# Adding the two halves of a block on ScalarE and VectorE instead of on TensorE, in a weight-streaming decoder layer

## The chip, the cores and the metric

One Trainium2 chip, all 8 cores. The kernel is one program that runs on every core. The time is device time in microseconds (us) of the slowest core; lower is better.

## What is computed

One layer of a decoder over 256 tokens, with 16 meta tokens in front, all in 32-bit floats. Cut to what matters:

```
h   = RMSNorm(x)                                   # 272 x 2048
z   = h @ W_in                                     # split into GLA q, k, v, r, lr; MLA cq, ckv, kr; gates za, zb
y_a = GLA(q, k, v, r, lr) @ W_a                    # gated linear attention
y_b = MLA(cq, ckv, kr)    @ W_b                    # latent attention, 16 heads
x   = x + (sigmoid(za) * y_a + sigmoid(zb) * y_b) @ W_out
x   = x + (silu(h2 @ W_g) * (h2 @ W_u)) @ W_down   # h2 = RMSNorm(x), hidden 5632
```

## The kernel before

Each core has 64 tokens of its own (`T` = 64) and computes one half of the output columns for them. It streams all the weights from HBM itself, as 268 panels in a fixed order (`ORDER`): 255 of 128 x 2048 elements (1 MB), eight of 512 KB (`UK`), one of 640 KB (`LK`), and four last ones of 256 KB. SyncE issues one DMA for each into a ring of 7 buffers (`RAW`); the DMA of panel p waits until TensorE has used panel p-7 (semaphore `used`).

There are two kinds of panel. Panels `LK`, `C`, `K` and `UK` are multiplied for all 272 positions. Each of these is split beforehand, into a rounded part (ScalarE, L543) and a remainder (VectorE, L848), and multiplied as three products (L1085, L1086, L1090). The order in which ScalarE and VectorE do these splits among their other work is written out by hand: `split_to(p)` does all the splits up to panel p at that place.

All other panels are for the 64 own tokens (`own_panel`, L1106; for `UV` L1443). The tokens are stationary and the weights move, 512 columns at a time. Since 64 tokens fill only half of the columns of the array, the even rows of tiles of the contraction are summed in partitions 0 to 63 of PSUM and the odd ones in partitions 64 to 127 (`psum[d * T:(d + 1) * T, ...]`). Mostly 8 panels make a block of 1024 columns; there are 32 blocks that go on as follows, and a last one, `DN`, that has another way out. Blocks use PSUM banks 0, 1 and 2, 3 in turn.

When a block is done:
1. ScalarE copies it from PSUM to `zs` (`evac`, L556), 128 partitions x 1024, for some blocks with a scale per partition (`r1d` or `r2d`), and raises `evac`.
2. TensorE turns it (`turn`, L1119): eight matmuls with 128 columns of `zs` as the stationary operand and `fold` as the moving one. `fold` is two 64 x 64 identities one above the other, so that each matmul transposes and adds the two halves at once. The result, 128 x 512 in PSUM bank `TURN`, has features in partitions and tokens in the free dimension. (Block `CQ` is half as wide: four matmuls.)
3. ScalarE or VectorE takes the result out of bank `TURN` (`gate`, `queries`, `gla_out`, ... ) and raises `taken`.

`turn` stands one to several panels after the end of its block, at places written out by hand (`TURN_R` and others, and the `if j == ...` lines), so that TensorE has other panels while ScalarE copies. There is one `zs`: the copy of block n waits for `turned` of block n-1. In the blocks from `WB` on and in the feed-forward blocks `GU` the takers are on VectorE.

The lines that the change and the prediction speak of follow.

Of the kernel before, what the change touches and what calls it, by code (L numbers as in the profile page):

```python
# [33 lines left out]
ALU = mybir.AluOpType  # L34
# [6 lines left out]
T = 64  # L41
# [114 lines left out]
def build(nc, x_keys, x_own, lk, uk, last_panel, panels, w2, gains, consts, out):  # L156
    ctx = ExitStack()
    with ctx:
# [25 lines left out]
        zero = put("zero", [T, T])  # L184
        fold = put("fold", [P, T])
        unfold = put("unfold", [T, P])
# [18 lines left out]
        rs = put("rs", [P, PAIRS])  # L205
        zs = put("zs", [P, BLOCK])
        sr_at = top[0]
# [123 lines left out]
        def _(sp):  # L331
# [34 lines left out]
            sp.dma_start(w2s[ROPE:LK, :], w2).then_inc(s("w2_in"), 16)  # L366
            const(fold[:, :], "fold")
            const(dup[:, :, :], "dup")
# [157 lines left out]
        def _(act):  # L526
# [23 lines left out]
            def evac(n, scale=None, late=2, banks=2):  # L550
                split_to(END[n] + late)
                act.wait_ge(used, END[n] + 1)
                if n:
                    act.wait_ge(s("turned"), n)
                o = zs[:, 0:512 * banks].rearrange("p (b c) -> p b c", b=banks)
                A(o, psum[:, 2 * (n % 2):2 * (n % 2) + banks, :], ACT.Copy,  # L556
                  **({} if scale is None else {"scale": scale[:, :]})).then_inc(s("evac"), 1)

# [275 lines left out]
        def _(dve):  # L834
# [17 lines left out]
            def block_of(n, late=4):  # L852
                split_to(END[n] + late)
                dve.wait_ge(s("turned"), n + 1)
                return tiles(psum[:, TURN, :])

            dve.wait_ge(s("gain_in"), 16)
            for f in range(KT):
# [27 lines left out]
            for r in range(GT // 2):  # L886
                if r == 1:
                    split_to(AT["C", 1] + 2)
                    dve.wait_ge(s("ss_done"), 1)
                    latent_half(0)  # L890
                if r == 3:
                    split_to(AT["C", 3] + 2)
                    latent_half(1)
                    dve.wait_ge(s("kr_dup"), 1)
                    dve.wait_ge(s("cos2_in"), 16)
                    V.tensor_tensor(krc[:, :], cos2[:, :], psum[:, MISC, 0:S], ALU.mult).then_inc(s("krc_done"), 1)
                split_to(LOGITS[r] + 5)
                dve.wait_ge(s("gl_done"), r + 1)
                e = ke[:, 2 * r:2 * r + 2, :]
                g = gl[:, 2 * (r % 2):2 * (r % 2) + 2, :]  # L900
                link(V.scalar_tensor_tensor(e, e, 0.0, g, ALU.min, ALU.subtract))
                V.memset(g[:, :, T:T + 1], 0.0)
                for d in range(2):
                    V.tensor_tensor_scan(g[:, d, 0:T], ones_s[:, 0:T], e[:, d, 0:T], 0.0, ALU.mult, ALU.add)
                    V.tensor_tensor_scan(g[:, d, T + 1:S], ones_s[:, T + 1:S], e[:, d, T:S - 1], 0.0, ALU.mult,
                                         ALU.add).then_inc(s("decay"), 1)
# [15 lines left out]

            gla_keys(0)
            split_to(LAT_SUMS + 2)
            dve.wait_ge(s("rlat_done"), 1)
# [22 lines left out]

            dve.wait_ge(s("after_in"), 16)
            causal(0)  # L950
            gla_keys(1)
# [4 lines left out]
            for k in range(LT):  # L956
# [3 lines left out]
            causal(1)  # L960
            gla_keys(2)
            split_to(P_KB + 25)
            last_keys(1)
# [4 lines left out]
            V.tensor_tensor(ckvt_last[LAST_1, :], psum[LAST_0, MISC, :], ckvt_last[LAST_0, :].bitcast(F32),  # L968
                            ALU.subtract).then_inc(s("ckvt_lo"), 1)
            causal(3)  # L970

            def own_pos(table):
                return table[:, 0:T].unsqueeze(1).broadcast_to([P, PAIRS, T])

            for j in range(8):
                split_to(P_UQ + 6 + 2 * j)
                if j == 3:
# [6 lines left out]
                    for h in range(2):  # L984
                        half = slice(h * T, (h + 1) * T)
                        last = V.tensor_tensor(qrope[half, :, half], qc[half, :, :], qs[half, :, :], ALU.add)
                    last.then_inc(s("qrope_done"), 1)

            def gla_out(b):
# [29 lines left out]
            dve.wait_ge(s("rq_done"), 1)  # L1019
            for i in range(PAIRS):  # L1020
                split_to(SCORED[i] + 2)
                if i and i != 4:
# [8 lines left out]
            gla_out(1)  # L1031
            last_p(0)
            last_p(1)
            def gla_branch(b, late):
# [4 lines left out]

            gla_branch(0, 4)  # L1040
            gla_branch(1, 3)

            for b in range(2):
                n = B_WB + b
                o = block_of(n, 3)
                g, m = sb[:, 8 * b:8 * b + 8, :], sa[:, 8 * b:8 * b + 8, :]
# [3 lines left out]
            for b in range(2):  # L1050
                n = B_WO + b
                o = block_of(n, 3)
                x = x2[:, 8 * b:8 * b + 8, :]
# [4 lines left out]

            for b in range(N_FB):
                block_of(B_GU + b)  # L1060
                dve.wait_ge(s("sg_done"), b + 1)
# [10 lines left out]
        def _(pe):  # L1072
# [38 lines left out]
            def turn(n, cols=8):  # L1111
# [6 lines left out]
                for t in range(cols):  # L1118
                    last = M(psum[:, TURN, t * T:(t + 1) * T], zs[:, t * P:(t + 1) * P], fold[:, :], start=True, stop=True)  # L1119
                last.then_inc(s("turned"), 1)  # L1120
# [58 lines left out]
            for i in range(4):  # L1179
# [3 lines left out]
                if i == 3:  # L1183
                    pe.wait_ge(s("logits_out"), GT // 2)
                    rope_key(False)
                    pe.wait_ge(s("fold_in"), 16)
                    turn(B_Q)
# [428 lines left out]
```

## Time and profile before

| | |
|---|---|
| median of 3 runs | 874.14 us (873.8 to 897.8) |
| profiled execution | 872.77 us |
| its span, slowest core (core 6) | 871.0 us; all cores 863.1 to 871.0 |
| TensorE busy | 726.1 us (83%) |
| TensorE weight loads busy | 359.5 us (41%) |
| VectorE, ScalarE, GpSimd busy | 111.4, 168.2, 111.9 us |
| moved by DMA | 277.94 MB, mean 319 GB/s |

The span is the time from the first to the last instruction of the slowest core; the profiled execution was 1.8 us longer than that. PE is TensorE's matmul side and PEld its weight loads, which run beside it; DVE is VectorE, ACT ScalarE, POOL GpSimd, SP SyncE. A 32-bit matmul shows as two records, a transpose as one. The ends of matmuls are modelled, so that a busy PE need not be at its peak.

### The profile page before, as it was taken

The numbers are of one execution on the slowest core, as the hardware profiler recorded it, in microseconds if no ns is written. First come the engines' busy times: TensorE is split into PE (matmuls) and PEld (weight loads), VectorE is DVE, ScalarE is ACT, GpSimd is POOL, SyncE is SP. The second block draws the span as 40 slices with busy tenths as digits, with TensorE's granted clock in tenths as the row PEclk, the third lists the DMA queues.
The fourth block names the chain that finished last, engine by engine and source line by source line (L and its number), as shares of the span: only waits on it lengthen the run. The fifth ranks groups of instructions, "written<-read, shape, count | busy, mean of one in ns | idle before, by whom it ended". The sixth has DMA issues, their size and how long they took to land.

```text
span 871.0 us, 9043 instructions; the slowest of 8 cores (863.1 to 871.0 us)
## 1 busy us (share of the span) xinstructions
PE 726.1 (83%) x3948; PEld 359.5 (41%) x3948; DVE 111.4 (13%) x166; ACT 168.2 (19%) x274; POOL 111.9 (13%) x117
## 2 busy tenths in 40 slices
PE   3999999999999999999976668767666676776676
PEld 1677657665555565344622124222212222221231
DVE  0545431310101331200000000000000000000000
ACT  1545131343223443431100000100000000000000
POOL 2036200025001456400000000000000000000000
PEclk9999999999999999999999999999999999999999
DMA  8998899999979989999999999999999999999994
GB/s 226 318 333 296 268 328 327 307 307 320 348 275 283 318 281 325 329 342 336 336 333 339 339 338 329 337 341 337 340 331 340 337 339 330 339 337 339 326 342 168
DMA packets 40919, 277.94 MB, mean 319 GB/s; under 512 B 4960, under 2 KB 5728, under 8 KB 8208
## 3 DMA queue, kind: packets, MB, share of 16 engines
q1 hardware_dynamic: 40880, 277.37, 95.5%
q8 instruction: 31, 0.51, 0.2%
q14 instruction: 8, 0.07, 0.0%
HBM read 277.09 MB, written 0.26 MB: 318 GB/s over the span
## 4 chain that ended last, share of the span: by engine, by line
PE 55%; DMA 44%; SPq 0%; issue 0%; DVEq 0%; DVE 0%
DMA raw<-in_panels 43%; PE psum L1106 27%; PE psum L1119 5%; PE psum L1085 4%; PE psum L1090 4%; PE psum L1086 4%; DMA xs<-in_keys 2%; PE psum L1134 1%; PE psum L1443 1%; PE psum L1273 1%; PE psum L1222 1%; PE psum L1412 1%; PE psum L1351 1%; PE psum L1353 1%; PE psum L1153 1%; PE psum L1274 0%
## 5 line engine op out<-in xcount | busy, mean ns | idle before, releaser
L1106 PE MATMUL psum<-raw,xg 128*64 128x512 f32 x704 | 173.4, 614 | 82.2 <-DMA raw<-in_panels 80.9
L1106 PEld LDWEIGHTS psum<-raw,xg 128*64 128x64 f32 x704 | 45.3, 138 | 200.6 <-DMA raw<-in_panels 121.4
L1106 PE MATMUL psum<-raw,h_own 128*64 128x512 f32 x480 | 118.1, 622 | 10.4 <-DMA raw<-in_panels 10.4
L1119 PEld LDWEIGHTS psum<-fold,zs 128*128 128x128 f32 x504 | 58.8, 191 | 21.1 <-issue 21.0
L1119 PE MATMUL psum<-fold,zs 128*128 128x64 f32 x504 | 62.6, 277 | 0.0
L1106 PE MATMUL psum<-raw,a 128*64 128x512 f32 x168 | 41.9, 619 | 19.5 <-DMA raw<-in_panels 19.5
L1106 PEld LDWEIGHTS psum<-raw,h_own 128*64 128x64 f32 x480 | 31.2, 139 | 61.1 <-issue 57.7
L848 DVE TENSOR_TENSOR wlo<-raw,whi 128x2048 fp32r<-128x2048 f32 (+2 forms) x21 | 41.7, 1984 | 115.0 <-ACT whi L543 114.9
L1085 PE MATMUL psum<-h_hi,whi 128*128 128x272 f32 (+1 forms) x208 | 53.8, 294 | 0.0
L1086 PE MATMUL psum<-h_lo,whi 128*128 128x272 f32 (+1 forms) x208 | 52.5, 287 | 0.0
L556 ACT ACTIVATE zs<-psum,r2d 128x1024 f32<-128x1024 f32 x11 | 12.3, 1114 | 174.4 <-PE psum L1106 174.4
L1106 PE MATMUL psum<-raw,sa 128*64 128x512 f32 x128 | 32.4, 632 | 13.3 <-DMA raw<-in_panels 13.3
L1085 PEld LDWEIGHTS psum<-h_hi,whi 128*128 128x128 f32 (+1 forms) x208 | 38.4, 185 | 8.9 <-issue 7.2
L1062 DVE TENSOR_TENSOR a<-psum,sg 128x256 f32<-128x256 f32 x11 | 4.7, 425 | 276.7 <-ACT sg L826 276.7
L1106 PE MATMUL psum<-raw,om 128*64 128x512 f32 x128 | 30.3, 602 | 11.2 <-DMA raw<-in_panels 10.5
L1086 PEld LDWEIGHTS psum<-h_lo,whi 128*128 128x128 f32 (+1 forms) x208 | 38.5, 185 | 0.0
L543 ACT ACTIVATE whi<-raw 128x2048 fp32r<-128x2048 f32 (+2 forms) x21 | 32.5, 1549 | 10.8 <-PE psum L1090 10.8
L556 ACT ACTIVATE zs<-psum 128x1024 f32<-128x1024 f32 x13 | 13.3, 1025 | 98.9 <-PE psum L1106 94.4
L1106 PEld LDWEIGHTS psum<-raw,a 128*64 128x64 f32 x168 | 11.5, 137 | 47.3 <-DMA raw<-in_panels 31.0
L1106 PE MATMUL psum<-raw,u 128*64 128x512 f32 x128 | 31.0, 605 | 0.0
L1106 PE MATMUL psum<-raw,og 128*64 128x512 f32 x128 | 29.9, 601 | 0.0
L1090 PE MATMUL psum<-h_hi,wlo 128*128 128x272 f32 (+1 forms) x208 | 28.2, 287 | 0.0
(226 smaller groups left out, 669.6 us busy)
## 6 DMA issues: line engine op xcount, KB each, us to landing
raw<-in_panels SPq DMA_DIRECT2D x255, 1024.0 KB, 18.1
raw<-in_uk SPq DMA_DIRECT2D x8, 512.0 KB, 6.9
xs<-in_keys SPq DMA_DIRECT2D x4, 512.0 KB, 15.8
raw<-in_end SPq DMA_DIRECT2D x4, 256.0 KB, 10.9
raw<-in_lk SPq DMA_DIRECT2D x1, 640.0 KB, 21.2
x<-in_own SPq DMA_DIRECT2D x1, 512.0 KB, 5.6
xs<-in_keys SPq DMA_DIRECT2D x2, 128.0 KB, 18.9
out<-ys SPq DMA_DIRECT2D x2, 128.0 KB, 2.3
```

What stands on the lines that cost most here:

```text
L543: A(high_of(p), raw[p % RAW][:, 0:width(p)], ACT.Copy).then_inc(hi_done, 1)
L556: A(o, psum[:, 2 * (n % 2):2 * (n % 2) + banks, :], ACT.Copy, **({} if scale is None else {"scale": scale[:, :]})).then_inc(s("evac"), 1)
L848: V.tensor_tensor(wlo[p % RAW][:, 0:n], raw[p % RAW][:, 0:n], high_of(p).bitcast(F32), ALU.subtract).then_inc(lo_done, 1)
L1085: M(o, w, rhs_hi[:, k0 + k, :], start=start and k == 0, stop=False)
L1086: M(o, w, rhs_lo[:, k0 + k, :], start=False, stop=False)
L1090: last = M(psum[0:step, KEYS + c, 0:S], lo[:, k, c * step:(c + 1) * step], rhs_hi[:, k0 + k, :], start=False, stop=stop and k == nk - 1)
L1106: last = M(psum[d * T:(d + 1) * T, 2 * (n % 2) + c, :], stationary(nk * (j - first) + k + d, c), w[:, k + d, c * 512:(c + 1) * 512], start ...
L1119: last = M(psum[:, TURN, t * T:(t + 1) * T], zs[:, t * P:(t + 1) * P], fold[:, :], start=True, stop=True)
L1134: last = TR(psum[:, TURNED_X[f % 4], k0:k0 + n], xs[0:n, j, f * P:(f + 1) * P], ident[0:n, 0:n])
L1153: last = M(psum[:, b, 0:S], w2s[ROPE:LK, t * P:(t + 1) * P], lr[ROPE:LK, :], start=True, stop=True)
L1222: last = M(psum[0:n, MISC, j * T:(j + 1) * T], ke[:, 2 * h + d, k0:k0 + n], qd[:, 2 * h + d, :], start=d == 0, stop=d == 1)
L1273: M(o, x, at_hi[:, :, t, :], start=t == 0, stop=False)
```

## The change

ScalarE now copies only the odd half of a block, from partitions 64 to 127 of PSUM to `zs`, which becomes 64 partitions x 1024 (semaphore `odd_out`). VectorE then adds the even half from partitions 0 to 63 of PSUM to it in place (`fold(n)`), with the scale of the even half where there is one, and raises `evac`. The turn is eight transposes of 64 rows x 128 columns against a 64 x 64 identity, in place of eight matmuls with `fold`. The 32 calls of VectorE's `fold(n)` are put by hand at places in its order. The table `fold` and its DMA go away.

```diff
-        fold = put("fold", [P, T])
-        zs = put("zs", [P, BLOCK])
+        zs = put("zs", [T, BLOCK])
-            const(fold[:, :], "fold")
 (ScalarE, evac)
-                A(o, psum[:, 2 * (n % 2):2 * (n % 2) + banks, :], ACT.Copy,
-                  **({} if scale is None else {"scale": scale[:, :]})).then_inc(s("evac"), 1)
+                A(o, psum[T:2 * T, 2 * (n % 2):2 * (n % 2) + banks, :], ACT.Copy,
+                  **({} if scale is None else {"scale": scale[T:2 * T, :]})).then_inc(s("odd_out"), 1)
 (VectorE)
+            def fold(n, scale=None, late=2, banks=2):
+                split_to(END[n] + late)
+                dve.wait_ge(s("odd_out"), n + 1)
+                o = zs[:, 0:512 * banks].rearrange("p (b c) -> p b c", b=banks)
+                even = psum[0:T, 2 * (n % 2):2 * (n % 2) + banks, :]
+                if scale is None:
+                    V.tensor_tensor(o, even, o, ALU.add).then_inc(s("evac"), 1)
+                else:
+                    V.scalar_tensor_tensor(o, even, scale[0:T, :], o, ALU.mult, ALU.add).then_inc(s("evac"), 1)
...
             gla_keys(0)
+            fold(B_R, r1d)
...
             dve.wait_ge(s("after_in"), 16)
+            fold(B_CQ, r1d, banks=1)
             causal(0)
...
+            fold(B_ZB, r1d)
             causal(3)
+            for b in range(3):
+                fold(B_UQ + b)
...
             for b in range(N_FB):
+                if b == 0:
+                    dve.wait_ge(s("r2_done"), 1)
+                fold(B_GU + b, r2d)
                 block_of(B_GU + b)
 (TensorE, turn; the wait for fold_in before turn(B_Q) goes too)
-                    last = M(psum[:, TURN, t * T:(t + 1) * T], zs[:, t * P:(t + 1) * P], fold[:, :], start=True, stop=True)
+                    last = TR(psum[:, TURN, t * T:(t + 1) * T], zs[:, t * P:(t + 1) * P], ident[0:T, 0:T])
```

## Rows read from the trace of the kernel before

**Rows 1.** Three stages: us, PE, PEld, DVE, ACT, POOL busy, PEclk, DMA share, GB/s.

```profile
18.30:319.10 300.80, 300.79 (x1822) 191.41 (x1824) 86.13 (x116) 106.19 (x169) 70.62 (x63) 0.99 0.93 310
319.10:424.30 105.20, 105.20 (x634) 55.63 (x634) 13.83 (x29) 33.96 (x69) 32.63 (x37) 1.00 0.98 326
424.30:865.50 441.20, 315.05 (x1484) 111.17 (x1485) 10.21 (x19) 25.63 (x33) 3.09 (x2) 0.98 0.98 332
```

**Rows 2.** SyncE's timeline, its last long run of issues: start, length, instructions.

```profile
319.14 526.67 SPq L348 DMA_DIRECT2D raw<-in_panels  x171
```

**Rows 3.** The chain that ended last: turns, and its first long DMA piece.

```profile
85.37 1.93 PE psum L1119 x16
...
138.51 1.04 PE psum L1119 x8
...
311.05 1.73 PE psum L1119 x16
...
424.26 16.76 DMA raw<-in_panels
```

**Rows 4.** The same chain: pieces of transposes.

```profile
141.42 0.59 PE psum L1231 x4
...
359.70 0.33 PE psum L1384 x3
```

**Rows 5.** By line: ns min/median/max, first and last start, shapes.

```profile
L1119 PEld LDWEIGHTS psum<-fold,zs x504: 186/192/192, 85.3 to 807.9; 128*128 128x128 f32 x168
L1231 PEld LDWEIGHTS psum<-ident,lat x12: 86/139/143, 141.3 to 195.2; 128*128 128x128 f32 x8, 128*16 128x16 f32 x4
L1384 PE MATMUL psum<-ident,sc_a x18: 272/273/331, 351.7 to 366.8; 128*128 128x128 f32 x12, 128*16 128x128 f32 x6
```

**Rows 6.** Timeline around blocks ZB and UQ: copies on ScalarE, turns on TensorE.

```profile
197.49 1.11 ACT L556 ACTIVATE zs<-psum,r1d 128x1024 f32<-128x1024 f32 x1 [0.69 <-PE psum L1106]
204.68 1.02 ACT L556 ACTIVATE zs<-psum 128x1024 f32<-128x1024 f32 x1
...
200.80 2.00 PE L1119 MATMUL psum<-fold,zs 128*128 128x64 f32 x16
207.54 2.00 PE L1119 MATMUL psum<-fold,zs 128*128 128x64 f32 x16
209.47 1.94 PE L1106 MATMUL psum<-raw,cq 128*64 128x512 f32 x8
```

**Rows 7.** VectorE: by line, one operand in PSUM; timeline, both in SBUF.

```profile
L915 DVE SCALAR_TENSOR_TENSOR qd<-psum,eb x1: 692/692/692, 94.7 to 94.7; 128x512 f32<-128x512 f32 x1
L882 DVE TENSOR_TENSOR lat<-psum,rb x2: 724/724/725, 62.7 to 84.8; 128x544 f32<-128x544 f32 x2
311.23 2.40 DVE L848 TENSOR_TENSOR wlo<-raw,whi 128x1024 fp32r<-128x1024 f32 x1 [4.03 <-ACT whi L543]
```

**Rows 8.** Timeline around block R: ScalarE, VectorE, and a piece of the chain.

```profile
111.16 1.11 ACT L556 ACTIVATE zs<-psum,r1d 128x1024 f32<-128x1024 f32 x1 [11.41 <-PE psum L1106]
...
113.06 1.74 DVE L928 SCALAR_TENSOR_TENSOR lat<-lat,gain,rlat 128x272 f32<-128x272 f32 x4 [3.05 <-ACT rlat L548]
...
119.55 2.01 PE psum L1090 x16
```

**Rows 9.** The chain where TensorE ran at half speed.

```profile
25.01 3.61 PE psum L1106 x8
...
240.68 3.02 PE psum L1106 x8
```

**Rows 10.** Slices of 20 us; columns as in Rows 1.

```profile
220.00:240.00 20.00, 20.00 (x135) 12.04 (x133) 2.67 (x4) 3.69 (x8) 0.00 (x0) 1.00 1.00 347
240.00:260.00 20.00, 20.00 (x114) 11.18 (x116) 0.00 (x0) 4.62 (x10) 0.00 (x0) 0.91 0.74 267
300.00:320.00 20.00, 20.00 (x122) 12.13 (x120) 6.56 (x10) 9.39 (x19) 9.57 (x7) 1.00 0.84 280
320.00:340.00 20.00, 20.00 (x122) 12.07 (x120) 4.18 (x6) 8.19 (x17) 11.76 (x9) 1.00 0.92 301
```

More of the change, by code:

```diff
@@ L896, in _ @@
                     V.tensor_tensor(krc[:, :], cos2[:, :], psum[:, MISC, 0:S], ALU.mult).then_inc(s("krc_done"), 1)
+                if r == 2:
+                    fold(B_Q, r1d)
                 split_to(LOGITS[r] + 5)
@@ L961, in _ @@
             gla_keys(2)
+            fold(B_R1, r1d)
             split_to(P_KB + 25)
@@ L987, in _ @@
                     last.then_inc(s("qrope_done"), 1)
+                    fold(B_ZB1, r1d)
+            fold(B_ZA, r1d)
             def gla_out(b):
@@ L1020, in _ @@
             for i in range(PAIRS):
+                if i in (3, 4):
+                    fold(B_V + i - 3)
                 split_to(SCORED[i] + 2)
@@ L1032, in _ @@
             last_p(0)
+            fold(B_ZA1, r1d)
             last_p(1)
@@ L1038, in gla_branch @@
                 V.tensor_tensor(g, o, g, ALU.mult).then_inc(s("taken"), 1)
-            gla_branch(0, 4)
-            gla_branch(1, 3)
+            for b in range(2):
+                fold(B_WA + b)
+                gla_branch(b, 4)
+            for b in range(2):
+                fold(B_UV + b)
             for b in range(2):
                 n = B_WB + b
+                fold(n)
                 o = block_of(n, 3)
@@ L1051, in _ @@
                 n = B_WO + b
+                fold(n)
                 o = block_of(n, 3)
@@ L1185, in _ @@
                     rope_key(False)
-                    pe.wait_ge(s("fold_in"), 16)
                     turn(B_Q)
```

## The prediction, made before the changed kernel was run

> **What bounds the kernel now.** I read the windows of three stages first [rows 1], then SyncE's queue [rows 2] and the chain that ended last [rows 3].
>
> From 18.3 to 319.1 us TensorE is busy for 300.79 of 300.80 us, while the DMA share is 0.93 and 310 GB/s are moved [rows 1]. The reader is to see two things there: TensorE never waits, and the stream does, since each DMA waits for TensorE to give a ring buffer back. This stage is TensorE's. In the last stage, from 424.3 us on, TensorE is busy for 315 of 441 us, the DMA share is 0.98 and the rate 332 GB/s: this stage is the stream's, and the chain shows it, for from 424.26 us on it runs mostly through the landings of panels [rows 3]. Between them, 319.1 to 424.3 us, both are full (share 0.98, 326 GB/s): TensorE eats up the ring's lead. The border that matters is therefore not where TensorE first waits but where the stream first has no slack left. I put it at 319.14 us, where SyncE's long last run of issues begins, 171 panels in 526.67 us, 3.08 us each [rows 2]; the slices are at 0.84 before it, 0.92 behind it, and at 0.98 or above on average to the end [rows 1, 10]. If TensorE gets to this place earlier by some time, the stream and the end should move by as much. TensorE's time saved later is worth little.
>
> **What a turn costs and will cost.** On the chain a turn of 16 records takes 1.93 us (1.73 us where it follows another small matmul), the turn of CQ with 8 records 1.04 us [rows 3]. 1.73 / 16 = 0.108 us a record, and about 0.2 us for coming from a wide matmul. Before 319.14 us the chain has eleven turns: Q, R, CQ, R1, ZB, three of UQ, ZB1, ZA and V; ten are full ones. Eleven fold steps and copies belong to them.
>
> The new turn is 8 transposes, one record each. The trace has transposes with an identity of 128 columns moving: four take 0.59 us, three take 0.33 us where they follow a small matmul [rows 4], so 0.11 us each and 0.15 us for coming from a wide matmul. One in three at that pace has 16 stationary columns instead of 128 [rows 5], so the 128 moving columns set the pace and not the load. In the new turn 64 columns move. The load of a 128-column slice as a transpose takes 139 ns, of 16 columns about 86, against 192 ns for a slice in the turn of now [rows 5]: 53 ns for 112 columns, so that the load shouldn't be what limits either. The lower bound is then half of 0.11 us, 0.055 us each: 0.15 + 8 x 0.055 = 0.59 us a turn. The upper bound is the pace that is seen, 0.11 us: 1.03 us. I take 0.07 us, near the lower end, because both parts of a transpose have shrunk to about 0.055 us by these rows, with something for the switch: 0.71 us. A full turn saves 1.93 - 0.71 = 1.22 us (0.90 to 1.34), CQ's 1.04 - 0.43 = 0.61 us (0.45 to 0.67). Ten full ones and CQ: 12.8 us (9.5 to 14.1).
>
> The Trainium skill ("TensorE: Matmul & The Clock Gate", the section on LDWEIGHTS) speaks against the low figure: a load takes its number of columns over 1.2 GHz, 107 ns for 128 columns. The turn of now agrees with it at 0.108 us a record. It would set the pace of the transposes as well, which is the first rival below.
>
> **What is added on the way.** ScalarE's copy has half the partitions and the same 1024 elements in each, so I leave it at 1.11 or 1.02 us [rows 6]. VectorE's fold reads one operand from PSUM. Rows of this kind give 692 ns for 512 elements and 724 ns for 544 [rows 7], about 0.16 us and 1.04 ns an element: 1.22 us for 1024. The floor is the same 1.2 us; the ceiling is the slowest remainder of 1024 elements, with both operands in SBUF, 2.40 us [rows 7]. I take 1.22 because both rows with an operand in PSUM give the same price an element, and the fold is of their kind. No gain is possible here: the step is new.
>
> So a block is ready for its turn 1.2 us later. Who waits? TensorE, if its turn stands less than that behind the copy. The narrow places in the first stage are two. ZB: the copy ends at 198.60, the fold at 199.8, the turn begins at 200.80 [rows 6], 1.0 us to spare. UQ's first: the copy ends at 205.70, the fold at 206.9, the turn begins at 207.54, 0.6 us to spare; copy and turn both follow the turn of ZB, so that both move forward alike. With a fold of 2.40 us TensorE would wait 0.6 us there and 0.2 us at ZB, 0.8 us in all. All other turns before 319.14 us begin 3.4 us or more behind their copy, read in the same way. This cover costs nothing as long as it holds; if it were gone, each turn would lose up to 1.2 us, which is the whole gain. Later two turns have less, WA's second and UV's second, with 0.6 and 1.0 us: they will stall by up to 1 us, in a stage where the stream rules.
>
> VectorE is in order, so what stands behind a fold waits too. Behind the fold of R stand four scalings of the latents, which began at 113.06 us; the copy ends at 112.27 and the fold at 113.5, so they come 0.4 us later, and the remainder of K2 behind them 0.4 us later than about 117.2, which TensorE wants at 119.55 [rows 8]. That is covered with 2 us. The fold of CQ stands ahead of `causal(0)` and puts it off by 0.7 us; the turned latents that want it come ten us later. Behind the folds of ZB and UQ VectorE has nothing due. Where the folds of R1, ZB1, ZA and V stand, it is idle or its next work waits for something later. VectorE has 86 us of work in the 301 us of the stage [rows 1] and gets 11 x 1.2 = 13 us more. GpSimd is passed by nothing. On SyncE's queue one issue goes, the 32 KB of `fold`, ahead of four panels; TensorE waits then for x and not for those: nothing. All of this I cost at zero.
>
> **Behind 319 us** there are 21 more turns on TensorE and as many folds. TensorE is idle 29% of the last stage [rows 1], so they are hidden, gain or loss. The way out of `DN` at the end isn't touched.
>
> **The sum.** 872.77 us of the profiled execution - 12.8 = 860.0; that execution is 1.4 us below the median of the runs, so 874.14 - 12.8 = 861.3 us. With the bounds of a turn it is 860.0 to 864.6, and up to 865.4 with the slow fold.
>
> **Rivals.**
> *The load sets the pace of the transposes.* For it: 0.11 us for every transpose that the trace has. Against: the third with 16 columns is no faster. Time: the upper bound of a turn, 9.5 us saved, 864.6 us. By the skill's figure alone 8 x 0.107 + 0.15 = 1.01 us a turn, an estimate, and a saving of 9.7 us. Chance 0.15.
> *The stream binds earlier.* In 220 to 240 us the DMA share is 1.00 at 347 GB/s [rows 10]; if the stream could go no faster there, the turns of ZB and UQ, at 200 to 223 us, gain nothing: 12.8 - 4 x 1.22 = 7.9 us saved, 866.2 us. Against: TensorE never waits there, and shares of 0.74 and 0.84 in two later slices leave 5 + 3 us to catch up in. Chance 0.12.
> *Nothing is gained.* The transposes cost what the matmuls did, or turns stall by what they save: 874 us. Chance 0.06.
> *Slower: the clock.* Transposes could let TensorE fall to 1.2 GHz. For it: the 8 matmuls right behind the first 24 transposes, at 25 us, take 3.61 us against 1.94 [rows 6, 9]. Once, at 240.68, after a run of one-column matmuls, 8 matmuls take 3.02 us, 1.1 us more, and the granted clock of that slice is 0.91 [rows 9, 10]; I put one fall at 1.6 us with what follows, 1.1 at the least. If each of eleven turns brought a fall: 11 x 1.6 - 12.8 = 4.8 us more, 878.9 us. It is a loss from the eighth fall on. In the last stage 3.02 us for a panel would still be below the stream's 3.08. Against: the transposes at 141 and 360 us run at full pace, and the clock of the middle stage is 1.00 with eight groups of them. The Trainium skill (same page, "Part 4: PE-mode transpose") says that transposes don't count as activity for the clock; the start agrees, the groups in the middle show that short ones do no harm. Chance 0.04.
> *More is gained.* Turns behind 319 us count as well, as 0.92 of 320 to 340 us is not full [rows 10]: V's second, ZA's second and WA's two, 4.9 us more, 856.4 us. Chance 0.05.
>
> **How the numbers follow.** The forecast has 0.58 and its own range is 860 to 865.4. The range of 8 in 10 takes in the first two rivals and the spread of single runs: 858 to 869. About 2% (17 us) is what can be told from no change here. Faster by more than that needs the last rival at its best, 0.03. Slower needs the clock with more than it costs in my sum, 0.02. Within: 0.95.
>
> **What would show it.** Turns on the chain of 0.6 to 0.75 us in place of 1.93; folds of 1.2 us; no wait of TensorE for a fold before the second of WA; SyncE's long run beginning at 306 to 307 us; the three stages with TensorE full until some 411 us and the same rate behind it. I am wrong if turns are 1.0 us (load), if the run begins at 306 but ends no earlier (stream), or if the clock falls in more slices than the one at 240.

## The result, and the profile after

The changed kernel takes 862.43 us (median of four runs, 860.96 to 862.77; the profiled one 862.52). Beside it the kernel before took 873.80 and 874.14 us. The ratio is 0.9864 [0.9847, 0.9881], 11.9 us less (10.4 to 13.4). Forecast were 12.8 us less, and the time lies in the range of 858 to 869. (Now and then an execution is slower because some pairs of cores get a lower clock, as two of the kernel before at 896.86 and 897.80 us; such executions are left out, and so are such cores in the spans below, and what is left is called undisturbed.)

The three stages of the slowest core, core 0; columns as in [rows 1], whose borders were 319.1 and 424.3 us:

```profile
18.18:306.70 288.52, 288.52 (x1738) 178.89 (x1740) 97.67 (x127) 106.85 (x169) 72.73 (x63) 0.97 0.98 322
306.70:411.70 105.00, 103.53 (x616) 51.46 (x616) 21.04 (x35) 35.69 (x71) 32.62 (x37) 1.00 0.99 329
411.70:855.20 443.50, 290.86 (x1332) 88.05 (x1333) 29.25 (x35) 24.08 (x31) 3.09 (x2) 0.99 0.98 330
```

TensorE is still never idle in the first stage, which has become 12.3 us shorter. The same bytes are moved in less time, so the DMA share went from 0.93 to 0.98 and the rate from 310 to 322 GB/s [rows 1]. Of the stream's slack there, 7% of the stage, 2% is left. The last stage is 2.3 us longer than before and its rate 330 instead of 332 GB/s: what was gained ahead is not all kept.

SyncE's last long run of issues, where [rows 2] had 319.14 and 526.67; here cores 0 to 7 in this order (start, length):

```profile
306.70 528.63 SPq L347 DMA_DIRECT2D raw<-in_panels  x171
305.09 526.96 SPq L347 DMA_DIRECT2D raw<-in_panels  x171
306.35 523.18 SPq L347 DMA_DIRECT2D raw<-in_panels  x171
304.48 525.15 SPq L347 DMA_DIRECT2D raw<-in_panels  x171
302.57 521.92 SPq L347 DMA_DIRECT2D raw<-in_panels  x171
304.67 526.56 SPq L347 DMA_DIRECT2D raw<-in_panels  x171
306.37 527.83 SPq L347 DMA_DIRECT2D raw<-in_panels  x171
305.53 525.91 SPq L347 DMA_DIRECT2D raw<-in_panels  x171
```

These eight lines hold the account of the profiled execution. The start of the run, called the border from here on, is 305.3 us as a median of the cores; in the kernel before the same lines start at 315.4 to 319.1, median 317.0. So the border came 11.7 us earlier. The length is 526.2 us in the median; before it was 519.0 to 526.7, median 522.7. So the run became 3.5 us longer. The difference of both, 8.2 us, is what the median span of the cores shows: 865.6 us before, 857.4 after. The kernel's time is that of the slowest core. In the profiled execution of before this was core 6 with 871.0 us, 5.4 over its median; after, it is core 0 with 860.7, 3.3 over its median. By the slowest core it is therefore 10.3 us in the spans, and 11.9 over the runs. Both sides are one profiled execution each, and the cores' spans on record for other executions of the two kernels (below) show that 8.2 us is too little.

The turns on the chain that ended last, where [rows 3] had 1.93, 1.04 and 1.73 us, and the clock's fall, where [rows 9] had 3.02:

```profile
84.81 0.49 PE psum L1148 x8
...
121.42 0.64 PE psum L1148 x8
...
135.22 0.39 PE psum L1148 x4
...
230.73 3.61 PE psum L1135 x8
...
299.71 0.64 PE psum L1148 x8
...
396.27 13.29 DMA raw<-in_panels
```

By line, all pieces of the new way out (ns min/median/max, first and last start, shapes), where [rows 5] had 192 ns for a load:

```profile
L1148 PEld LDWEIGHTS psum<-ident,zs x252: 134/139/142, 84.4 to 797.2; 64*128 64x128 f32 x126
L554 ACT ACTIVATE zs<-psum x13: 1021/1021/1024, 198.3 to 511.2; 64x1024 f32<-64x1024 f32 x13
L861 DVE TENSOR_TENSOR zs<-psum,zs x13: 1209/1217/1218, 199.3 to 512.3; 64x1024 f32<-64x1024 f32 x13
L863 DVE SCALAR_TENSOR_TENSOR zs<-psum,r2d,zs x11: 1275/1276/1276, 538.8 to 791.9; 64x1024 f32<-64x1024 f32 x11
```

The timeline at the two narrow places, the turn of ZB and the first of UQ, and at the two that were to stall, the second of WA and the second of UV (idle before it in brackets), where [rows 6] had the copies and turns of ZB and UQ:

```profile
192.25 1.11 ACT L554 ACTIVATE zs<-psum,r1d 64x1024 f32<-64x1024 f32 x1 [0.69 <-PE psum L1135]
193.39 1.28 DVE L863 SCALAR_TENSOR_TENSOR zs<-psum,r1d,zs 64x1024 f32<-64x1024 f32 x1 [1.13 <-ACT zs L554]
195.56 0.71 PE L1148 MATMUL psum<-ident,zs 64*128 64x64 f32 x8
...
199.35 1.22 DVE L861 TENSOR_TENSOR zs<-psum,zs 64x1024 f32<-64x1024 f32 x1 [0.59 <-ACT zs L554]
201.15 0.71 PE L1148 MATMUL psum<-ident,zs 64*128 64x64 f32 x8
...
402.03 0.71 PE L1148 MATMUL psum<-ident,zs 64*128 64x64 f32 x8 [0.62 <-DVE zs L861]
...
411.90 0.71 PE L1148 MATMUL psum<-ident,zs 64*128 64x64 f32 x8 [0.26 <-DVE zs L861]
```

ZB's fold ends at 194.67, 0.9 us ahead of its turn; UQ's ends at 200.57, 0.6 us ahead. Neither turn has idle time before it. The two late ones wait 0.62 and 0.26 us for their folds.

### The profile page after: what moved, and what is told of

It is laid out like the page before. It is cut to its first block, busy times and chain, and to the rows that moved or that the text cites. A ratio compares the mean times of both kernels' runs of the same rounds, so it can differ in the third digit from the quotient of the medians.

```text
span 860.7 us, 8570 instructions; the slowest of 8 cores (851.6 to 860.7 us)
## 1 busy us (share of the span) xinstructions
PE 688.0 (80%) x3696; PEld 319.7 (37%) x3696; DVE 149.2 (17%) x198; ACT 169.1 (20%) x274; POOL 114.0 (13%) x117
## 4 chain that ended last, share of the span: by engine, by line
DMA 50%; PE 49%; SPq 0%; issue 0%; DVEq 0%; DVE 0%
DMA raw<-in_panels 48%; PE psum L1135 25%; PE psum L1114 4%; PE psum L1119 4%; PE psum L1115 4%; DMA xs<-in_keys 2%; PE psum L1163 1%; PE psum L1148 1%; PE psum L1301 1%; PE psum L1250 1%; PE psum L1440 1%; PE psum L1379 1%; PE psum L1381 1%; PE psum L1182 1%; PE psum L1302 0%; PE psum L1303 0%
## 5 line engine op out<-in xcount | busy, mean ns | idle before, releaser
L863 DVE SCALAR_TENSOR_TENSOR zs<-psum,r2d,zs 64x1024 f32<-64x1024 f32 x11 | 14.0, 1276 | 209.3 <-ACT zs L554 209.3
L554 ACT ACTIVATE zs<-psum,r2d 64x1024 f32<-64x1024 f32 x11 | 12.2, 1111 | 187.0 <-PE psum L1135 187.0
L1135 PE MATMUL psum<-raw,om 128*64 128x512 f32 x128 | 32.4, 631 | 17.0 <-DMA raw<-in_panels 17.0
L861 DVE TENSOR_TENSOR zs<-psum,zs 64x1024 f32<-64x1024 f32 x13 | 15.8, 1216 | 137.1 <-ACT zs L554 137.1
L554 ACT ACTIVATE zs<-psum 64x1024 f32<-64x1024 f32 x13 | 13.3, 1022 | 106.9 <-PE psum L1135 102.8
L1119 PEld LDWEIGHTS psum<-h_hi,wlo 128*128 128x128 f32 (+1 forms) x208 | 26.8, 185 | 0.0
```

Of the source, the lines that this page charges most:

```text
L554: A(o, psum[T:2 * T, 2 * (n % 2):2 * (n % 2) + banks, :], ACT.Copy, **({} if scale is None else {"scale": scale[T:2 * T, :]})).then_inc(s( ...
L861: V.tensor_tensor(o, even, o, ALU.add).then_inc(s("evac"), 1)
L863: V.scalar_tensor_tensor(o, even, scale[0:T, :], o, ALU.mult, ALU.add).then_inc(s("evac"), 1)
L1119: last = M(psum[0:step, KEYS + c, 0:S], lo[:, k, c * step:(c + 1) * step], rhs_hi[:, k0 + k, :], start=False, stop=stop and k == nk - 1)
L1135: last = M(psum[d * T:(d + 1) * T, 2 * (n % 2) + c, :], stationary(nk * (j - first) + k + d, c), w[:, k + d, c * 512:(c + 1) * 512], start ...
```

## The experiments

The theory: the gain is the shorter time of the turns ahead of the border on TensorE, and nothing else of the change; the stream's own run behind it takes as long as before. The rivals: the copy of half the rows and the add beside it bring (or cost) something by themselves; the turns behind the border count too; the stream has no room left in the first stage; the clock takes a part back. The border is only a mark in the list of issues: the last small panel stands ahead of it, and no run tests more closely where the stream's slack ends. Each run is read by its border and its span, both as medians over the undisturbed cores of its profile, and by the ratio to the kernel before on the same chip where there is one. Three chips were used, one for each group below, and the stream's pace differs between them, so spans are compared within a group.

### First group: which turns carry the gain

None of these has a ratio to the kernel before.

**The turn as ordinary matmuls over the same 64 rows.** All of the change but the kind of the eight instructions of a turn:

```diff
-                    last = TR(psum[:, TURN, t * T:(t + 1) * T], zs[:, t * P:(t + 1) * P], ident[0:T, 0:T])
+                    last = M(psum[:, TURN, t * T:(t + 1) * T], zs[:, t * P:(t + 1) * P], ident[0:T, 0:T], start=True, stop=True)
```

> The changed kernel with the copy of the odd half and the add of the even one as they are, but with the turn as eight ordinary matmuls of the 64-row slices with the 64 x 64 identity. Theory (the gain is the turn's time on TensorE alone): an ordinary matmul is two records again and its pace is set by the load of 128 columns, whatever the rows, so a turn takes 1.9 us on the chain; the copy and the add on two engines cost at most 1 us in all; the time is that of the kernel before, ratio 0.998 to 1.003. Rival (the copy and add themselves, or 64 rows instead of 128, bring part of it): turns of 1.0 to 1.5 us or a ratio of 0.990 to 0.996.

868.79 us at best; border 317.4 us and span 860.8 on the six undisturbed cores. The whole gain at the border is gone.

**The transposes ahead of the border three times.** Each writes the same result again:

```diff
-                for t in range(cols):
+                for t in list(range(cols)) * (3 if n <= B_V else 1):
```

> The changed kernel with every transpose of the first eleven turns (up to the first block of V) done three times; the result is the same. Theory (TensorE's time ahead of the last long run of issues moves the stream one for one): 16 more transposes at 0.06 us a full turn, 1.0 us, ten and a half times, so that the run of issues begins 10 us later than in the changed kernel and the time is 10 us above it, ratio to the kernel before 0.997 to 1.000. Rival (the stream is as much of a bound there): the run of issues begins later, but the time is only 3 to 6 us above the changed kernel, ratio 0.990 to 0.994.

865.04 us at best; border 315.8, span 860.1 on the six undisturbed cores. A full turn now takes 1.64 us, the old one took 1.93: the new kind of turn brings next to nothing when it is nearly as long as the old one.

**The transposes behind the border three times.**

```diff
+                for t in list(range(cols)) * (3 if n > B_V else 1):
```

> The changed kernel with every transpose of the other 21 turns (from the second block of V on) done three times; the result is the same. Theory: 21 us more work on TensorE, all of it behind the place from which the stream is the bound, so nothing: ratio to the kernel before 0.985 to 0.988, as the changed kernel. Rival (turns count until TensorE first waits, at 411 us): four of them count, 4 us, ratio 0.990 to 0.992. Rival (all turns count): ratio 1.01.

848.45 and 848.75 us in undisturbed runs, border 304.1, span 845.8. The border is that of the changed kernel. Against the first run of this group the border is 13.3 us earlier and the span 15.0 us shorter.

**Much of TensorE's work taken out ahead of the border.** The products of the low halves are left out for the panels C and K, so this kernel computes these with less precision; late turns are not tripled here:

```diff
-                        M(o, w, rhs_lo[:, k0 + k, :], start=False, stop=False)
+                        if ORDER[p][0] not in ("C", "K"):
+                            M(o, w, rhs_lo[:, k0 + k, :], start=False, stop=False)
```

> The changed kernel without the product of the low part of h with the high part of the weights in panels C and K (this product is left out of the output). That takes 192 records at 0.125 us, 24 us, off TensorE before 185 us. Theory: after the change the stream has little slack left in the first stage (share 0.98 of 290 us, 6 us), so the time falls by 4 to 9 us below the changed kernel, ratio to the kernel before 0.975 to 0.982, and TensorE waits for panels in the first stage. Rival (one for one as in the change): 22 to 24 us less, ratio 0.960, with no waits of TensorE before some 390 us.

838.52 and 840.28 us (a third execution took 847.82), border 292.9, span 836.8. The slowest core up to the median border, and a stretch of that (columns as in [rows 1]):

```profile
18.00:292.90 274.90, 262.98 (x1512) 151.23 (x1512) 97.66 (x123) 106.36 (x168) 69.38 (x61) 0.99 0.98 332
100.00:186.00 86.00, 78.79 (x468) 44.88 (x469) 28.56 (x31) 31.79 (x40) 5.87 (x10) 1.00 1.00 341
```

TensorE is now idle for 11.9 of the 274.9 us, 7.2 of them in a stretch where the DMA share is 1.00. The border is 11.2 us earlier than in the run before it, the span 9.0 us shorter. Up to this core's own border, at 297.9 us, it has 1544 records, against 1738 in the changed kernel: 194 fewer, at 0.125 us each on the chain some 24 us, and less than half of them came out at the border. This is the limit that the second rival of the prediction spoke of; it lies behind the present change, not within it.

### Second group: the clock, and a better version

**The changed kernel again**, as the measure of this group.

> The changed kernel once more, for comparison with the other kernels of this set. Ratio to the kernel before 0.985 to 0.988.

Its six undisturbed cores in the profile: border 304.8, span 855.6.

**Eighteen records of warm-up ahead of the first transposes.**

```diff
+                if j == 0:
+                    pe.wait_ge(s("ones_set"), 1)
+                    for _ in range(9):
+                        M(psum[:, MISC, 0:P], ones[:, :], ones[:, :], start=True, stop=True)
```

> The changed kernel with nine matmuls of a table of ones into an unused bank after the first panel, while TensorE waits for x from 13 to 18 us; they change nothing in the result. At the start the first 48 transposes and the eight matmuls between them run at half speed, some 14 us. Theory A (transposes keep a clock that is already high): the first 24 transposes take 3.5 to 5 us in place of 6.7 and all behind them comes 3 to 5 us earlier, the last long run of issues too. Theory B (transposes count as idle for the clock, as in the Trainium skill, TensorE: Matmul & The Clock Gate, Part 4): the clock falls again within the transposes, and at most 1 us is gained.

857.85, 859.29 and 862.28 us, ratio 0.9845 [0.9809, 0.9881]; border 303.5, span 854.2. TensorE at the start, of the slowest core here and then of the changed kernel (start, length, what, idle before it):

```profile
13.29 2.95 PE L1196 MATMUL psum<-ones 128*128 128x128 f32 x18
17.65 4.28 PE L1163 MATMUL psum<-ident,xs 128*128 128x128 f32 x24 [1.41 <-DMA xs<-in_keys]
21.86 1.94 PE L1135 MATMUL psum<-raw,h_own 128*64 128x512 f32 x8
25.48 4.96 PE L1163 MATMUL psum<-ident,xs 128*128 128x128 f32 x24 [1.69 <-DMA xs<-in_keys]
30.38 3.68 PE L1135 MATMUL psum<-raw,h_own 128*64 128x512 f32 x8
```

```profile
18.18 6.70 PE L1163 MATMUL psum<-ident,xs 128*128 128x128 f32 x24 [3.61 <-DMA xs<-in_keys]
24.82 3.68 PE L1135 MATMUL psum<-raw,h_own 128*64 128x512 f32 x8
28.43 4.31 PE L1163 MATMUL psum<-ident,xs 128*128 128x128 f32 x24
32.67 1.51 PE L1135 MATMUL psum<-raw,h_own 128*64 128x512 f32 x6
```

With ordinary matmuls ahead of them the first 24 transposes take 4.28 us instead of 6.70, and the panel behind them 1.94 instead of 3.68. On this core TensorE then waits twice for the input that is late anyway (1.41 and 1.69 us), the clock falls after the second wait (at 28.4 us), and the gain is gone. On the other seven cores the clock stayed up until 222 us or later. In the median of the cores issue 9 comes at 30.5 us, where the changed kernel of this group has 33.5, and the border 1.3 us earlier. The two ratios to the kernel before overlap (0.9845 and 0.9864).

**The run of one-column matmuls shortened.** It stands ahead of the one place inside the first stage where the clock falls. The rope part of the squares is added on VectorE, and eight small matmuls remain of 24:

```diff
+            dve.wait_ge(s("taken"), B_UQ + 3)
+            for h in range(2):
+                half = slice(h * T, (h + 1) * T)
+                heads = qsq[half, :, :].rearrange("p (i h) t -> p h i t", h=2)[:, h]
+                last = V.tensor_tensor(heads, heads, rsq[half, :, :], ALU.add)
+            last.then_inc(s("q_squares"), 1)
...
-                    M(o, qsq[:, 2 * i:2 * i + 2, :].rearrange("p h t -> p (h t)"), ones[:, 0:1], start=True, stop=False)
-                    for h in range(2):
-                        half = slice(h * T, (h + 1) * T)
-                        last = M(o[half, :], rsq[half, i, :], ones[half, 0:1], start=False, stop=True)
+                    last = M(o, qsq[:, 2 * i:2 * i + 2, :].rearrange("p h t -> p (h t)"), ones[:, 0:1], start=True, stop=True)
```

> The changed kernel with the squares of the rotary parts added to those of the others on VectorE, so that the sums for the query norms are 8 matmuls of one column instead of 24. In the changed kernel these take 4.5 us on TensorE and the 8 matmuls behind them 3.6 us instead of 1.9, at half speed. Theory: the sums take 1.7 to 2.5 us, the clock falls less or not at all, so that the last long run of issues begins 2 to 5 us earlier than in the changed kernel; since the stream has little slack left, 1 to 4 us of it arrive in the time. Rival: the stream binds and nothing arrives, ratio as the changed kernel.

857.22 and 857.89 us, ratio 0.9819 [0.9795, 0.9843]; border 301.1, span 854.6. The chain of this kernel at that place:

```profile
225.92 1.88 PE psum L1332 x16
227.79 1.87 PE psum L1142 x8
...
238.89 14.43 DMA raw<-in_uk
```

The eight matmuls take 1.87 us where the changed kernel has 3.61, so the clock no longer falls there, on any of the eight cores. Some 10 us later the chain runs through the landing of a panel: TensorE has caught up with the stream inside the first stage. The border came 3.7 us earlier than in the changed kernel of this group, the span in this one profile only 1.0 us shorter.

**Both together.**

> Both of the above together. Theory: if both save TensorE time, 5 to 9 us at the last long run of issues but only up to 6 us in the time, ratio to the kernel before 0.979 to 0.984. Rival (one for one): as many us in the time as at the run of issues.

855.90, 857.38 and 859.67 us, ratio 0.9820 [0.9789, 0.9852]; border 300.2, span 850.5. Its slowest core ran both groups of 24 transposes at full pace; on four of the other cores the clock fell at 26 to 29 us:

```profile
17.30 4.25 PE L1170 MATMUL psum<-ident,xs 128*128 128x128 f32 x24
21.48 1.94 PE L1142 MATMUL psum<-raw,h_own 128*64 128x512 f32 x8
24.26 4.28 PE L1170 MATMUL psum<-ident,xs 128*128 128x128 f32 x24 [0.85 <-DMA xs<-in_keys]
```

These two have the shortest times of this group, and both compute all of the reference. Their intervals overlap with that of the changed kernel in the next group (0.9825 [0.9786, 0.9864]), so by the kernel's time alone a gain over it is not shown. The spans of the cores say more. Each execution has them on record, not the profiled one alone. These are the medians over all executions of the group, of all pairs of cores (0 and 1, 2 and 3, and so on) of which neither had a mean granted clock below 0.97; the number of spans stands behind:

```
before 869.2 (42)   change_again 857.5 (26)   warm 853.4 (26)   qnorm 853.3 (22)   qnorm_warm 852.0 (30)
```

By them the change brought 11.7 us, and the shortened sums 4.2 us more where the border came 3.7 us earlier: the landing in the chain does not mean that the gain is lost. The warm-up brought 4.1 us, both together 5.5.

### Third group: the first three again, beside the kernel before

**The changed kernel.**

> The changed kernel a third time, to be timed beside the next three. Ratio to the kernel before 0.985 to 0.988.

860.20, 861.90 and 862.08 us, ratio 0.9825 [0.9786, 0.9864]; border 304.2, span 856.6. The result is found again.

**The turn as ordinary matmuls** (the edit of the first group).

> The same kernel as in the first set (turns as ordinary matmuls of 64 rows, copy and add on two engines). There its turns took 1.93 us as before the change, and the last long run of issues began some 10 us later than with transposes. Theory: ratio to the kernel before 0.998 to 1.002. Rival (taking the add off TensorE brings something by itself): 0.990 to 0.996.

871.06 and 871.96 us, ratio 0.9951 [0.9893, 1.001]: the interval holds 1, so no difference from the kernel before is shown. Border 316.9, where the kernel before has 317.0; span 866.5. Its turns on the chain, its loads by line and its long run of issues (core 0):

```profile
84.20 1.73 PE psum L1148 x16
...
122.04 1.93 PE psum L1148 x16
...
137.12 1.03 PE psum L1148 x8
```

```profile
L1148 PEld LDWEIGHTS psum<-ident,zs x504: 182/188/188, 83.8 to 807.0; 64*128 64x128 f32 x168
```

```profile
319.54 523.58 SPq L347 DMA_DIRECT2D raw<-in_panels  x171
```

With half the rows loaded and half the rows contracted, a turn costs what it did over 128 rows: 1.93, 1.03 and 1.73 us, and a load 188 ns against 192. So the split of the copy and the add over two engines, and the halved rows, bring nothing by themselves. From this kernel to the changed one the border moves by 12.7 us and the span by 9.9 us.

**The transposes ahead of the border three times.**

> The same kernel as in the first set (the transposes of the first eleven turns done three times). There the last long run of issues began 10 to 11 us later than in the changed kernel. Theory: the time follows one for one, ratio to the kernel before 0.997 to 1.001. Rival (part of it is swallowed by the stream): 0.990 to 0.995.

The six undisturbed cores have border 316.5 and span 868.6. On one of them, core 4, a full turn of 24 transposes takes 1.63 us, and CQ's of 12 takes 0.89:

```profile
122.05 1.63 PE psum L1148 x24
...
136.85 0.89 PE psum L1148 x12
```

**The transposes behind the border three times.**

> The same kernel as in the first set (the transposes of the last 21 turns done three times). Theory: as the changed kernel, ratio to the kernel before 0.985 to 0.988. Rival (the four turns before TensorE first waits count): 0.990 to 0.992.

855.71, 856.93, 858.01 and 858.64 us, ratio 0.9785 [0.9748, 0.9822]; border 304.2, span 852.4. One of the tripled turns on the chain, and its run of issues (core 3):

```profile
358.55 1.64 PE psum L1148 x24
```

```profile
305.88 521.13 SPq L347 DMA_DIRECT2D raw<-in_panels  x171
```

The border is that of the changed kernel to 0.1 us. A microsecond more in every late turn costs nothing, so the turns behind the border don't count for the gain. The time is even 4 us lower than the changed kernel's, which neither the theory nor a rival had.

**What the groups say together.** The border follows the time of the early turns: 304 to 305 us where they take 0.64 us, 316 to 317 where they take 1.64 or 1.93, by whatever means. Between two issues ahead of the border the time is TensorE's alone, and it is the same on each core to 0.1 us. These are the distances, in us, between the issues of some panels (numbered in the order of the stream, the 7 ahead of Q counted; issue 93 is the border), on undisturbed cores:

```
                     9 to 64   64 to 72       72 to 93       9 to 93
before               191.3     30.7 or 32.1   61.9           284.0 or 285.4
matmul_turn(_2)      191.2     30.7 or 32.1   62.2           284.1 or 285.5
thrice_early(_2)     189.1     30.4 or 31.7   61.6           281.1 or 282.4
the changed kernel   181.6     29.4 or 30.8   59.6           270.6 or 272.0
thrice_late(_2)      181.6     29.4 or 30.8   59.6           270.6 or 272.0
qnorm                181.6     25.5           59.6 to 61.0   266.7 to 268.2
```

(One core of matmul_turn had 192.9 in the first column.) The first column holds the turns of Q, R, CQ, R1, ZB and UQ, the second ZB1's and the clock's fall, the third ZA's and V's first. The clock's fall has two lengths, 1.4 us apart: in the kernel before, the three cores with the long one take 3.68 us for the eight matmuls behind the sums, the others 2.74 to 3.45. Which a core gets changes from one execution to the next: the long one was on three of eight cores before, on all eight after, on six of eight in change_3 and on two of eight in thrice_late_2.

The run behind the border does not have one length. These are the medians over the undisturbed cores of the profiles:

```
late turns long:   before 522.7, matmul_turn_2 521.5, thrice_late_2 521.5
late turns short:  change 526.2, change_again 524.5, change_3 524.5, warm 524.7,
                   qnorm 528.0, qnorm_warm 524.7, thrice_early_2 526.0
first group, long:  matmul_turn 516.4, thrice_late 514.3
first group, short: thrice_early 518.7 (no_low 515.9)
```

Within one chip the pairs that differ in the late turns alone are change_3 with thrice_late_2 (524.5 to 521.5) and matmul_turn_2 with thrice_early_2, nearly (521.5 to 526.0). Since each number is of one profile a kernel, the spans of all executions are the better witness. The medians of the other two groups, taken as in the second:

```
third group:  before 868.4 (72)   change_3 856.4 (36)   matmul_turn_2 867.7 (46)
              thrice_early_2 866.5 (32)   thrice_late_2 853.1 (40)
first group:  before 858.5 (24)   matmul_turn 860.0 (18)
              thrice_early 859.2 (34)   thrice_late 844.5 (24)   no_low 834.8 (28)
```

From the kernel before to the changed one 13.4 us are saved between issues 9 and 93, and the cores end 12.0 us earlier (11.7 in the second group). From matmul_turn_2 to change_3 it is 13.5 and 11.3 us, from matmul_turn_2 to thrice_early_2 3.0 and 1.2. In each of these pairs the late turns became short, and 1.4 to 2.2 us are missing at the end. From change_3 to thrice_late_2 nothing changes ahead of the border, the late turns become long, and the cores end 3.3 us earlier; in the first group, from thrice_early to thrice_late, 10.5 us ahead become 14.7 at the end. So the direction is the same in all pairs and the size lies between some 1 and 4 us; the mix of long and short falls of the clock blurs each by up to 1 us. The kernel before and the one that differs from it by the copy, the add and the halved rows alone, matmul_turn(_2), lie 0.7 us apart in the third group and 1.5 the other way in the first, so the copy and the add bring nothing by themselves. How TensorE's work could slow or speed a stream that it doesn't hold up is open; an effect of when eight cores ask for the same HBM is a guess, and no run here tests it.

## Why the prediction was right or wrong

**What bounds the kernel.** Held. The border, and not TensorE's first idle time, is what counted. It was forecast at 306 to 307 us for the profiled core and is at 306.70, on another core than before, which is in part luck: the median core's moved by 11.7 us. Matmul turns and tripled early turns put it back to 316 or 317, tripled late turns leave it.

**The cost of a turn.** The step was mis-sized, on the careful side. Behind wide matmuls a turn takes 0.64 us, not 0.71, and CQ's 0.39, not 0.43; the one behind a small matmul (it starts at 84.81) takes 0.49 us, which is 8 x 0.061. The 0.15 us for coming from a wide matmul is seen again. By the chain, eight turns went from 1.93 to 0.64, V's from 1.73 to 0.64, CQ's from 1.04 to 0.39 and the first from 1.93 to 0.49: 10.3 + 1.1 + 0.65 + 1.4 = 13.5 us instead of 12.8. (The sum of the prediction took V's turn at 1.93 us too, although [rows 3] has it at 1.73, which is 0.2 us too much.) The choice of 0.07 over 0.11 us was right, since the first rival's pace isn't seen: a transpose with 64 moving columns goes at 0.061 us while its load takes 139 ns in its line, and the load overlaps. For ordinary matmuls the load does look like the limit: with 64 rows or 128, a record takes 0.108 to 0.12 us. The rule of the Trainium skill ("TensorE: Matmul & The Clock Gate", on LDWEIGHTS), 107 ns for a load of 128 columns, agrees with the ordinary matmuls' 0.108 us and not with the transposes; by it a turn would have been 1.01 us, an estimate from that figure, and it is 0.64.

**The sum at the border.** Held, once like is compared with like. From issue 9 to issue 93 the kernel before takes 284.0 or 285.4 us, the changed one 270.6 or 272.0: 13.4 us less in either case, where the chain's turns give 13.5. Column by column it is 9.7 us for eight turns (9.8 by the chain), 1.3 for one and 2.3 for two (2.4). In the median of the cores only 11.7 us are seen. One microsecond of the rest lies ahead of issue 9, which came at 32.3 us before and 33.3 after, with cores up to 5 us apart in both. The other part is the clock: all eight cores had its long fall after, three of eight before. Neither belongs to the change.

**The copy, the fold and the narrow places.** Held. The copy is unchanged at 1.02 and 1.11 us. The fold takes 1.22 us, and 1.28 with the scale, which had no row and was put at 1.22. ZB had 0.9 us to spare (forecast 1.0), UQ's first 0.6 (forecast 0.6). WA's second and UV's second waited, 0.62 and 0.26 us, in a stage where it costs nothing. Nothing that stands behind a fold on VectorE came late for TensorE.

**The same rate behind the border.** This step failed. I had written that from the border on the stream and the end move 1:1, and that what happens to the later turns is hidden, gain or loss. In the profiled pair the stream's run got 3.5 us longer in the median of the cores, which takes 30% of the 11.7 us back: 8.2 us in the median span. Over all executions of the third group it is less, but it is there: 13.4 us saved ahead of the border, 12.0 at the end, and 11.7 in the second group. The profiled execution of the kernel before has a median core of 865.6 us where the two groups have 868.4 and 869.2, so it was probably a quick one for most cores, and 8.2 us should not be taken for the effect of the change. That the kernel's time fell by 11.9 us, near the forecast, has two sides that lie against each other: the turns saved 0.7 us more than forecast, and some 1.5 us were lost behind the border, a term that the sum did not have. The nearness of the total is in part luck. A forecast that sums on one profiled core takes this core's luck with it.

**What can be told from no change.** The prediction put about 2%, 17 us, as what can be told from no change here. That was wrong: 11.9 us is 1.4%, and the interval of 10.4 to 13.4 us lies well clear of nothing; the third group found it again, 0.9825 [0.9786, 0.9864].

**The later turns.** Their gain was put at nothing, and they gain nothing: TensorE is idle for 34% of the last stage, and tripling them leaves the border alone. They were also thought free of any effect. The runs say that short ones go with a slower stream: tripling their transposes made the cores end 3.3 us earlier. The way is open.

**The rivals.** The stream binding earlier did not take effect within this change: the turns of ZB and UQ, which this rival wrote off, are in the first column above, with their full saving. But it's close. With 4 us more taken out (the shortened sums) the chain goes through a landing at 238.89 us, though the cores still end 4.2 us earlier, and with 24 us taken out less than half comes through. The clock did not fall for the eleven turns, nor with 24 transposes in each; between the start and the border it fell in one place, as before, behind the one-column matmuls (3.68 us for eight matmuls on all eight cores). My text asked for no slice but the one at 240, and ahead of the border that held; in the last stage, where TensorE waits for panels, the clock falls now and then in both kernels. More gained, by V's second to WA's second turn: not seen.

## What to carry to other kernels

A turn by transposes of half the rows costs a third of one by matmuls, but the saving is only worth what lies ahead of the place from which another resource has no slack; find that place in the issue times of the transfers, not in the idle time of the engine, and see how much slack is left ahead of it before counting on the next saving. Check the saving between two issues that lie wholly in the bounded stretch, where all cores agree to 0.1 us, since the start, the clock and the slowest core each scatter by as much as a small change brings. Judge the end by the cores' spans of all executions: the one profile of the kernel before gave 8.2 us for what was 12. Where a stream is said to keep its rate, take that for a term with an error of its own: half a per cent of 520 us is as much as two turns.

## What the runs showed of the hardware

- A transpose of 64 rows with 64 moving columns goes at 0.061 us, one of 128 rows with 128 moving columns at 0.11 us [rows 4]; no run parts the rows from the moving columns. Its load takes 139 ns over 64 rows and over 128 [rows 5]. An ordinary matmul's load takes 188 ns over 64 rows, 192 over 128. For neither kind does the number of rows matter to the load.
- ScalarE's copy of 1024 elements takes 1.02 us (1.11 with a scale) for 64 partitions as for 128.
- The clock did not fall for transposes as such. 24 of them in a row (16 with 128 rows and eight with 16, in groups of three) take 4.25 to 4.28 us behind ordinary matmuls and 6.70 us where they come first. The Trainium skill ("TensorE: Matmul & The Clock Gate", "Part 4: PE-mode transpose") says that they don't count as activity for the clock; that the clock was low behind the first 24 (3.68 us for eight matmuls) agrees, and that it was still high behind 24 that followed a warm-up (1.94 us) shows that they needn't bring it down either. On one core of eight in the kernel with the warm-up, and on four of eight in the one with both, it fell at 26 to 29 us, about the second group of 24 and the waits ahead of it; no run tells which of the two did it.
- Between two issues of a stage that TensorE bounds, eight cores agreed to 0.1 us over 191 us, while their starts lay 5 us and their ends 8 to 9 us apart.
- A full stream of all eight cores takes 3.05 to 3.09 us a panel of 1 MB, by the length of the long run over 171, on two of the chips, and 3.01 to 3.03 on the third. 1.5% of 520 us is 8 us, most of what the change brought.
